# Down projection of a Strassen-Winograd MLP: five fixed chunks of row pairs replaced by a sliding band

**Trace summary.** One profiled execution on the slowest core, in us unless ns is written; L12 is line 12 of the kernel. 1 busy time (PEld: TensorE's weight loads), 2 busy tenths in 40 slices (PEclk: granted clock), 3 DMA queues, 4 the chain that ended last, 5 costly groups with the idle time before them and its releaser, 6 DMA issues.

```text
span 2808.6 us, 45767 instructions
## 1 busy us (share of the span) xinstructions
PE 2649.6 (94%) x19211; PEld 2577.4 (92%) x19211; DVE 1734.0 (62%) x2367; ACT 1101.8 (39%) x1548; POOL 636.0 (23%) x343
## 2 busy tenths in 40 slices
PE   5899999999999899959999999999999897988989
PEld 5899999998888899959999999999999897988978
DVE  6845444422213632387777777777777787888987
ACT  4233455443334522243333333333333434344443
POOL 3633232222222333201010111101011221222221
PEclk8999999999999999979999999999999999999999
DMA  6322222222223174224344434434444534344243
GB/s 198 83 65 75 70 68 78 72 75 72 60 66 109 52 206 115 62 54 120 105 128 119 129 105 120 119 106 122 119 133 108 182 122 148 95 134 135 91 133 115
DMA packets 446438, 299.64 MB, mean 107 GB/s; under 512 B 16368, under 2 KB 435932, under 8 KB 445660
## 3 DMA queue, kind: packets, MB, share of 16 engines
q1 hardware_dynamic: 429604, 283.42, 35.7%
q10 hardware_dynamic: 16632, 13.31, 1.5%
HBM read 252.83 MB, written 43.87 MB: 106 GB/s over the span
## 4 chain that ended last, share of the span: by engine, by line
PE 82%; DVE 9%; DMA 3%; ACT 3%; issue 1%; SPq 0%; ACTq 0%; POOL 0%; DVEq 0%
PE pair L703 81%; DMA stage<-glu_spill 3%; DVE scratch L1552 1%; DVE dx_lo L1544 1%; ACT scratch L1087 1%; DVE scratch L1544 1%; ACT L1087 1%; ACT dx_hi L1087 1%; DVE f_lo L1544 1%; DVE xtok L1552 1%; PE pair L912 1%; DVE xq L1552 0%; DVE xT_half L1544 0%; DVE gx_lo L1544 0%; PE pair L734 0%
## 5 line engine op out<-in xcount | busy, mean ns | idle before, releaser
L703 PE MATMUL pair<-gx_hi,f_hi 128*128 128x288 f32 x2464 | 732.1, 297 | 31.8 <-DVE gx_lo L1544 31.8
L703 PE MATMUL pair<-gx_lo,f_hi 128*128 128x288 f32 x2464 | 729.0, 296 | 0.0
L703 PE MATMUL pair<-gx_hi,f_lo 128*128 128x288 f32 x2464 | 726.5, 295 | 0.0
L621 POOL TENSOR_TENSOR w_lo<-raw,w_hi 128x1024 fp32r<-128x1024 f32 x138 | 344.0, 2495 | 778.5 <-ACT w_hi L1087 777.8
L703 PE MATMUL pair<-h_hi,w_hi 128*128 128x288 f32 x2208 | 487.9, 303 | 20.3 <-DVE h_lo L1544 19.2
L1087 ACT ACTIVATE f_hi<-f_raw 128x1024 fp32r<-128x1024 f32 (+2 forms) x336 | 294.5, 877 | 528.5 <-PE pair L703 518.8
L703 PEld LDWEIGHTS pair<-gx_hi,f_hi 128*128 128x128 f32 x2464 | 463.9, 188 | 33.7 <-issue 33.7
L703 PE MATMUL pair<-h_lo,w_hi 128*128 128x288 f32 x2208 | 475.4, 297 | 0.0
L703 PE MATMUL pair<-h_hi,w_lo 128*128 128x288 f32 x2208 | 475.0, 297 | 0.0
L703 PEld LDWEIGHTS pair<-gx_hi,f_lo 128*128 128x128 f32 x2464 | 466.2, 189 | 0.0
L703 PEld LDWEIGHTS pair<-gx_lo,f_hi 128*128 128x128 f32 x2464 | 464.8, 189 | 0.0
(11 more groups left out here) (209 smaller groups left out, 3109.7 us busy)
## 6 DMA issues: line engine op xcount, KB each, us to landing
raw<-in_w_in_dram SPq DMA_DIRECT2D x52, 1024.0 KB, 5.6
f_raw<-in_w_gate_dram SPq DMA_DIRECT2D x44, 1024.0 KB, 5.8
f_raw<-in_w_up_dram SPq DMA_DIRECT2D x44, 1024.0 KB, 9.1
f_raw<-in_w_down_dram SPq DMA_DIRECT2D x48, 512.0 KB, 5.0
f_raw<-in_w_down_dram SPq DMA_DIRECT2D x32, 640.0 KB, 6.8
raw<-in_w_out_dram SPq DMA_DIRECT2D x16, 1024.0 KB, 6.1
stage<-glu_spill SPq DMA_DIRECT2D x21, 576.0 KB, 5.1
stage<-glu_spill SPq DMA_DIRECT2D x14, 720.0 KB, 6.5
```

The lines of the kernel that those rows point to most:

```text
L621: pool.tensor_tensor(lo, src, hi.bitcast(F32), ALU.subtract).then_inc(S["lo_done"], 1)
L703: return nc.tensor.matmul(out, lhsT, rhs, start=start, stop=stop, **kw)
```

**Timings so far.**

| what | value |
|---|---|
| time, median of three runs | 2811.56 us (2810.4 to 2812.43) |
| the profiled execution | 2810.29 us, span 2808.6 us |
| mean granted TensorE clock | 0.976 |
| TensorE busy over the span | 94% |
| VectorE, ScalarE, GpSimd busy | 62%, 39%, 23% |
| DMA | 299.64 MB, mean 107 GB/s |

**Reference program.**

```python
D_MODEL = 2048
D_FF = 5632
...
    x = x + jnp.concatenate([ya, yb, yc, yd], axis=-1) @ pr['w_out']
    h2 = _rms(x, pr['ln2'])
    x = x + (jax.nn.silu(h2 @ pr['w_gate']) * (h2 @ pr['w_up'])) @ pr['w_down']
```

**Modification.**

- The 22 row pairs enter and leave one by one. Pair m is used by the eight units FIRST[m] to FIRST[m]+7 of the down stage, and unit t makes output unit t modulo 8 from all the pairs in the band then (2 to 6). There are 38 down units; products times pairs stay the same, 1232.
- The activation blocks are combined and split once, in the gate stage, and stored as high and low parts (`glu_spill` has room for both). They are loaded into six slots, both parts of all seven blocks of a pair at once.
- The combinations of the activations (`combine_glu`) and all low parts of the weights move from GpSimd to VectorE; GpSimd has no work in the MLP.
- Sums of result banks are kept in `acc`, six partial blocks of each output unit. On the first visit ScalarE copies the banks, later VectorE adds banks, three of the four times two banks in one instruction. The final combination comes in the last eight units, and the residual is loaded (`x_back`) and added once, in the third visit.
- In the down stage product 5 comes ahead of product 4.

```diff
 POS = range(7)
+IN_FIRST = (0, 1, 2, 3, 4, 5, 6)
+IN_SECOND = (0, 1, 2, 3, 5, 4, 6)
 UG = FF // P
-CHUNK_PAIRS = (5, 5, 4, 4, 4)
-CHUNK_AT = (0, 5, 10, 14, 18)
-NC = len(CHUNK_PAIRS)
 UD = KT // 2
-U_ALL = UG + NC * UD
+FIRST = (0, 0, 1, 2, 4, 6, 9, 10, 11, 12, 13, 15, 18, 19, 20, 21, 22, 24, 30, 30, 30, 30)
+SLOTS = 6
+U_ALL = UG + FIRST[-1] + UD
 LAST_C = U_ALL - UD
 PRODUCTS = 7 * U_ALL
-POOL_LO = (0, 5)
-def by_pool(u, p):
...
+PLACE = (0, 4, 3, 5, 1, 2, 6)
+def at_step(s):
+    u, i = divmod(s, 7)
+    return u, (IN_FIRST if u < UG else IN_SECOND)[i]
+def step_of(u, p):
+    return 7 * u + (IN_FIRST if u < UG else IN_SECOND).index(p)
+def window_of(u):
+    t = u - UG
+    inside = [m for m, f in enumerate(FIRST) if f <= t < f + UD]
+    return inside[0], inside[-1] + 1
 def pairs_of(u):
-    return 8 if u < UG else CHUNK_PAIRS[chunk_of(u)]
+    return 8 if u < UG else window_of(u)[1] - window_of(u)[0]
 def banks_of(u):
@@ -181,17 +185,18 @@
     return None
-def chunk_after(u):
-    if u >= UG - 1 and (u - (UG - 1)) % UD == 0 and u < LAST_C:
-        return (u - (UG - 1)) // UD
-    return None
...
-            def load_stage(c, p):
-                i, j0, n = 7 * c + p, CHUNK_AT[c], CHUNK_PAIRS[c]
...
+                sp.wait_ge(S["in_hi"], 14 + j + 1)
+                sp.dma_start(glu_dram[j, 0], glu_hi[:, :, :].bitcast(F32)).then_inc(S["glu_spilled"], 16)
+                sp.wait_ge(S["in_lo"], 14 + j + 1)
+                sp.dma_start(glu_dram[j, 1], glu_lo[:, :, :].bitcast(F32)).then_inc(S["glu_spilled"], 16)
+            def load_pair(m):
+                if m < SLOTS:
+                    sp.wait_ge(S["f_used"], 7 * (UG - 1) + min(2 * m + 1, 7))
+                    sp.wait_ge(S["glu_spilled"], 32 * (m + 1 if m < 4 else UG // 2))
+                else:
+                    sp.wait_ge(S["f_used"], 7 * (UG + FIRST[m - SLOTS] + UD))
+                for i, dst in enumerate((dx_hi, dx_lo)):
+                    sp.dma_start(dst[m % SLOTS][:, :, :].bitcast(F32), glu_dram[m, i]).then_inc(S[f"rows_loaded{m % SLOTS}"], 16)
+            def load_x(v):
+                if v > 0:
+                    sp.wait_ge(S["x_made"], 40 + v)
+                sp.dma_start(x_back[:, :, :].rearrange("p (k t) n -> p k (t n)", k=2),
+                             xT_dram[2 * v:2 * v + 2].rearrange("k p t -> p k t")).then_inc(S["xT_loaded"], 16)
...
             for u in range(U_ALL):
-                c = chunk_after(u)
-                if c is None:
...
+                if u == UG - 1:
+                    load_pair(0)
+                    load_pair(1)
+                next_unit(u)
+                if u == UG - 1:
+                    load_pair(2)
+                    load_pair(3)
                 if u < UG and u % 2 == 1:
                     spill_glu(u // 2)
-                if u == UG - 1:
-                    sp.wait_ge(S["f_used"], 7 * UG)
...
+                if u == UG:
+                    load_pair(4)
+                    load_pair(5)
+                for m in range(SLOTS, UG // 2):
+                    if UG + FIRST[m - SLOTS] + UD - 1 == u:
+                        load_pair(m)
+                if 0 <= u - UG - 2 * UD + 1 < UD:
+                    load_x(u - UG - 2 * UD + 1)
...
-            def lo_ahead(s):
-                u, p = divmod(s + 2, 7)
...
-            def product(u, p):
-                s, n, v = 7 * u + p, pairs_of(u), before_in_banks(u)
-                if v is not None:
+            def product(s):
+                u, p = at_step(s)
+                n, v = pairs_of(u), before_in_banks(u)
+                if v is not None and v < UG:
                     if p == 0:
                         pe.wait_ge(S["x_taken"], v + 1)
                     elif p < 4:
                         pe.wait_ge(S["u_evac"], 5 * v + (1, 4, 5)[p - 1])
-                if p == 4:
-                    pe.wait_ge(S["u_evac"], 5 * u + 2)
...
+                elif v is not None and p < 4:
+                    name, value = read_of(v, 3 if p < 2 else 4)
+                    pe.wait_ge(S[name], value)
+                    if p == 1 and v < UG + UD:
+                        pe.wait_ge(S["u_evac"], 5 * UG + v - UG + 1)
+                if u < UG:
+                    if p == 4:
+                        pe.wait_ge(S["u_evac"], 5 * u + 2)
+                    elif p == 5:
+                        pe.wait_ge(S["banks_copied"], u + 1)
+                    elif p == 6:
+                        pe.wait_ge(S["u_evac"], 5 * u + 3)
+                elif p > 3:
+                    name, value = read_of(u, 1 if p == 5 else 2)
+                    pe.wait_ge(S[name], value)
                 if u == 1 and p == 2:
                     pe.wait_ge(S["rstd_ready"], 2)
-                if u < UG:
-                    x_hi, x_lo = gx_hi[:, 6 - p], gx_lo[:, 6 - p]
...
+                pe.wait_ge(S["lo_by_dve"], s + 1)
                 wh, wl, dst = f_hi[s % 3], f_lo[s % 3], psum_of(u, BANK_OF[p])
                 for j in range(n):
                     if u == 0 and j % 4 == 0:
                         pe.wait_ge(S["in_lo"], 2 * p + j // 4 + 1)
+                    if u < UG:
+                        x_hi, x_lo = gx_hi[:, 6 - p, j, :], gx_lo[:, 6 - p, j, :]
+                    else:
+                        m = window_of(u)[0] + j
+                        if p == 0 and FIRST[m] == u - UG:
+                            pe.wait_ge(S[f"rows_loaded{m % SLOTS}"], (16 if m % SLOTS < 5 else 0) + 32 * (m // SLOTS + 1))
+                        x_hi, x_lo = dx_hi[m % SLOTS][:, PLACE[p], :], dx_lo[m % SLOTS][:, PLACE[p], :]
                     for q, (w, x) in enumerate(((wh, x_hi), (wh, x_lo), (wl, x_hi))):
-                        m = mm(dst, w[:, j * P:(j + 1) * P], x[:, j, :], p < 4 and j == 0 and q == 0,
+                        m = mm(dst, w[:, j * P:(j + 1) * P], x, p < 4 and j == 0 and q == 0,
                                j == n - 1 and q == 2, skip_group_check=p > 3)
                 m.then_inc(S["f_used"], 1)
...
-            def d_hi_slot(c, p, u):
-                i, n = 7 * c + p, CHUNK_PAIRS[c]
-                act.wait_ge(S[f"stage{i % 2}_loaded"], 16 * (i // 2 + 1))
-                act.wait_ge(S["f_used"], 7 * u + p + 1)
-                own.tell(fn(dx_hi[p][:, 0:n, :], stage[i % 2][:, 0:n, :], ACT.Copy), "in_hi")
+            def glu_hi_of(j):
+                act.wait_ge(S["t_made"], 4 * j + 4)
+                if j > 0:
+                    act.wait_ge(S["glu_spilled"], 32 * j)
+                own.tell(fn(glu_hi[:, :, :], glu_t[:, 1:8, :], ACT.Copy), "in_hi")
...
+            def first_visit(u, p):
+                dst = acc[u - UG]
+                if p in (0, 3, 5, 6):
+                    act.wait_ge(S["f_used"], step_of(u, p) + 1)
+                    if p == 0:
+                        copied = fn(dst[:, 4, :], psum_of(u, X), ACT.Copy)
+                    elif p == 3:
+                        copied = fn(dst[:, 3:6:2, :], psum_two(u, Z), ACT.Copy)
+                    elif p == 5:
+                        copied = fn(dst[:, 0, :], psum_of(u, X), ACT.Copy)
+                    else:
+                        copied = fn(dst[:, 1:3, :], psum_two(u, Z), ACT.Copy)
+                    own.tell(copied, "banks_copied")
...
-            def d_lo_slot(c, p):
-                i, n = 7 * c + p, CHUNK_PAIRS[c]
-                dve.wait_ge(S["in_hi"], 14 + i + 1)
-                own.tell(tt(dx_lo[p][:, 0:n, :], stage[i % 2][:, 0:n, :], dx_hi[p][:, 0:n, :].bitcast(F32), ALU.subtract),
-                         "in_lo")
+            def combine_glu(j):
+                dve.wait_ge(S["glu_ready"], 2 * j + 2)
+                b12, b11, b22, b21, t1, t2, t3, t4 = [glu_t[:, i, :] for i in range(8)]
+                own.tell(tt(t1, b12, b11, ALU.subtract), "t_made")
+                own.tell(tt(t3, b22, b12, ALU.subtract), "t_made")
+                dve.wait_ge(S["t_made"], 4 * j + 1)
+                own.tell(tt(t2, b22, t1, ALU.subtract), "t_made")
+                dve.wait_ge(S["t_made"], 4 * j + 3)
+                own.tell(tt(t4, b21, t2, ALU.subtract), "t_made")
+            def glu_lo_of(j):
+                dve.wait_ge(S["in_hi"], 14 + j + 1)
+                own.tell(tt(glu_lo[:, :, :], glu_t[:, 1:8, :], glu_hi[:, :, :].bitcast(F32), ALU.subtract), "in_lo")
             def take(u, p, dst, x):
@@ -2074,73 +2113,94 @@
             def evacuate_unit(u, p):
-                first, second = slice(0, HT), slice(HT, TOK)
-                if u >= UG:
-                    v = (u - UG) % UD
-                    x1, x2 = xT_tile(2 * v), xT_tile(2 * v + 1)
                 if p == 1:
-                    dve.wait_ge(S["p1_ready"], u + 1)
+                    dve.wait_ge(S["banks_copied"], u + 1)
                     take(u, p, u2_sb[:, :], p1_sb[:, :])
                 elif p == 2:
                     dve.wait_ge(S["u_evac"], 5 * u + 1)
                     take(u, p, q5_sb[:, :], u2_sb[:, :])
                 elif p == 3:
```

(203 more changed lines are left out.)

49 lines of the change are left out of this document (11 added, 38 removed).

**After the run.** The kernel now needs 1.1% less time.

The changed kernel takes 2780.54 us (median of four runs, 2776.99 to 2784.09), the kernel before 2810.98 us: 0.9889 of it (95% interval 0.9877 to 0.9902), so 30 us less, where 51 us less were predicted. The profiled execution is one of the slower two; its span is 2782.2 us.

What follows compares the result with a forecast made beforehand. TensorE was taken to bound both MLP stages. The down stage's 491 us of matmuls plus 41 (18 VectorE, 8 first pairs, 10 reloads, 5 clock) gave 532, 51 less; 2811.6 - 51 = 2760 us, range 2740 to 2783.

Steps and rivals of the forecast that it cites:

- The stands at the changes of chunk: Down stage: staged rows and their split come late, engines idle 68.4 us and 39.7 us, partly at once; the band removes this.
- The start of the stage: Down stage, first pairs: 8 us put on top of the 491 us of matmuls.
- 10 us for reloading pairs: Down stage: reloading pairs of 2 MB behind weights on one queue costs 10 us.
- 18 us for VectorE in short units and the last six: Down stage, units of two or three pairs and last six with final sums: VectorE needs TensorE's time or more, 18 us.
- 420 matmuls in a window of four pairs: Down stage before, window without chunk change: 420 matmuls, not full pace, because VectorE is busy 53 us of 60.
- The durations it used: Down stage, four pairs: VectorE 11 x 0.685, one add 0.45, three estimated 0.75, 10.2 us against TensorE's 11.2.
- The gate stage: Gate and up stage: VectorE gains 4.4 us per two units with 12 free; none expected on the path, at most a few us.
- The way to a slower kernel: Gate stage: VectorE's new 97 us delay TensorE's low parts and show in full, about 2857 us; slower 0.04.
- The clock: Down stage: a lower clock after waits costs 5 us.
- the missing 92 us: Down stage before: 583 us against 491 at full pace; put down to chunk changes and VectorE's load at four pairs.

**Why the prediction had the direction right and the gain too high.**

**What brought the time down, and what took half of it back.** The kernel before lost 65 us at the four changes of chunk: with the reloading and splitting of the blocks for chunks 2 to 5 left out of it, it took 2745.0 us against 2810.1. The change removes these stands, and it should have gained nearly as much. It gained 30 us, since it made a new stand: `x_back`, the block of the residual, has one buffer and is requested behind a wait for the unit's end and behind the 2 MB of a new row pair. VectorE, which has its next sums and low parts behind that add in its program, stood 29.2 us for it, TensorE 25.1 us, and with the clock that was lost on top this cost 37 us: with the request alone moved ahead the kernel took 2743.3 us against 2780.5. With `x_back` requested as late as in the change but ahead of the pair it took 2753.2 us, so 27 of the 37 us were the pair ahead of the block and 10 us the late request (31.6 and 5.6 us by the matmuls of the stretch). With the residual left out altogether it took 2744.9 us, so nothing more is to be had from that block.

**The stands at the changes of chunk: right in kind.** The prediction said that staged rows and their split came late there and that the band ends this. Both stand. The start of the stage was put at 8 us and cost 12.3 us (17.6 before); in its first 24 us the DMA was busy all the time, at 394 GB/s:

```profile
2216.50:2240.00 23.50, 19.18 (x117) 18.11 (x116) 17.08 (x32) 12.29 (x24) 0.00 (x0) 0.85 1.00 394
```

The Trainium skill, DMA: Bandwidth & Descriptors, section Specifications, gives 435 GB/s as the ceiling of the fabric. The mean of 394 GB/s is near it; single slices of one us in this stretch come out at up to 468 GB/s, above that figure, and here the trace decides.

**"10 us for reloading pairs": the step that failed.** The reloading of pairs cost some 47 us: the 37 us by way of `x_back`, and 10 us in stands around 2340 us (3 us) and 2660 us (8 us), where TensorE waits by way of VectorE for weights (`f_raw`) that land late, as the chain shows at the latter place:

```profile
2656.50 0.38 SPq L555
2656.89 0.04 issue
2656.93 9.02 DMA f_raw<-in_w_down_dram
2665.95 0.02 issue
2665.97 0.82 DVE s_buf L1568
```

Pairs were asked for near these weights at both places: at the first, two together at 2327 us and one at 2338 us, with the weights at 2335 and 2347 us; at the second, one 6 us ahead of the weights and one 2 us behind. That these 10 us are the pairs' doing is argued from this; no run left pairs out there.

The prediction had pairs wait behind weights on the one queue, at 10 us without a row for it. It was the other way round: small blocks and weights that are needed soon waited for pairs. It did not follow the order of the queue, which transfer stands behind which wait and which large transfer, and it did not name the residual's return at all. Over the stretch from 2460 to 2600 us bandwidth was not short: it moved 207 GB/s with the request moved and 178 without. But in the 8.6 us in which a block was waited for, the DMA was at a share of 0.88 and 344 GB/s, and then idle for 5 us; so its place in the burst decided. Around 2340 us the DMA was full for longer, 15 us at 389 GB/s, and there bandwidth itself may be the limit.

The Trainium skill, DMA: Bandwidth & Descriptors, section Anatomy of one DMA — SWDGE (gpsimd) path, says that a semaphore wait happens on the issuing sequencer, before the transfer is handed over (the section is on transfers that GpSimd issues; here SyncE issues them). This case agrees: the blocks that stood behind such a wait in the program cost 6 to 10 us in all against the ones asked for ahead of it.

**"18 us for VectorE in short units and the last six": wrong, about nothing in the last units.** In the last eight units, sums included, TensorE ran at full pace (155 and 156 matmuls in 20 us) with VectorE busy 18.7 of 20 us. The prediction had read 420 matmuls in a window of four pairs as VectorE's limit; that window held the beginning of a change of chunk. Cut in steps of 20 us, the old kernel too shows 153 matmuls between the changes, VectorE busy 18.6 of 20 us. The durations it used were fair: 0.686 us for 512 columns and 0.750 us for two banks at once (estimated 0.75), 10.2 us per unit of 11.2. A busy share of over 90% did not delay anything there. The program makes the low parts two products ahead; that this is what gave the room was not tried. The units of two and three pairs lie in the stands of the start and of 2660 us, which are counted above. VectorE's part in these is not split off; at 2660 us the chain goes for 9.0 us through the weights' transfer and for 1.8 us through VectorE.

**The gate stage: right.** VectorE took on 4.1 us per two units (four sums and a split of 2.25 us) and TensorE still made 452 or 453 matmuls in 60 us. The way to a slower kernel, 97 us of this in full on the path, did not happen.

**The clock: the right kind, too small.** The 5 us were meant for the whole stage; behind `x_back` alone it was 12 us, from stands of up to 7 us. Windows of 20 us with long stands have a granted clock down to 0.83 of full speed, a mean of time at 2.4 and at 1.2 GHz; in the windows from 2440 and from 2560 us, in which TensorE worked through, it is 1.00.

The Trainium skill, TensorE: Matmul & The Clock Gate, section What's actually happening, says that the clock falls to 1.2 GHz when TensorE has been idle, and comes back after sustained work; these windows agree.

**A term that was left out: the transposes of the result.** Between the products of the last eight units TensorE transposes the result. The prediction counted products alone and called the missing 92 us "of two kinds", but these transposes are in both kernels. From 2690 to 2770 us after the change TensorE is busy without a break; the 554 products there are worth 73 us at 0.132 us each, so the 60 transposes took some 7 us, an estimate:

```profile
L1074 PE MATMUL pair<-ident,acc x60: 270/272/273, 2704.2 to 2768.2; 128*128 128x128 f32 x48, 128*64 128x128 f32 x12
```

**In sum**, 51 us were predicted and 30 came. The down stage was to take 532 us and took 556 in the profiled execution. That is 37 us more for pair reloads (47 in place of 10, the clock behind `x_back` within), 4 us more at the start and 7 us for the transposes, against 18 us less for VectorE and 5 us less for the clock as a term of its own: 557 us. The profiled execution is 4 us above the median, so the median is 20 us above the forecast. It lies within the range of 2740 to 2783 us by 2.5 us, and that is in part luck: 48 us that were missing from the sum met 23 us that were too much in it.

**What to carry to other kernels.**

When reloads move to one queue, write down its order beside the time at which each transfer is needed: a small block that an engine needs soon goes ahead of waits for free buffers and ahead of transfers of megabytes, and two moved lines were worth 37 us here. Read an engine's limit in windows shorter than the phases of the kernel; a window that holds a bit of a stand looks like saturation. And count the clock with each repeated stand: here it added half again to the waits (25 us of waiting, 37 us lost).

**What the runs showed of the hardware.**

VectorE's instructions on two SBUF tensors took longer where GpSimd worked beside them. The fourth weight sum, 1024 columns from two SBUF tensors, ran beside `combine_glu` of GpSimd in every second unit of the gate stage before (ns min/median/max):

```profile
L1544 DVE TENSOR_TENSOR s_buf<-f_raw,s_buf x27: 1218/1839/1839, 1502.9 to 2085.3; 128x1024 f32<-128x1024 f32 x27
L1544 DVE TENSOR_TENSOR s_buf<-f_raw x27: 1217/1217/1220, 1510.6 to 2093.0; 128x1024 f32<-128x1024 f32 x27
```

With GpSimd idle after the change it takes 1.218 us each time. In the down stage one add of 288 columns took 1.35 us on average before (x40), against 0.46 us for one of the same size after:

```profile
L1544 DVE TENSOR_TENSOR xT_half<-xT_half,glu 128x288 f32<-128x288 f32 x40 | 54.1, 1353 | 1.4
```

```profile
L1568 DVE TENSOR_TENSOR acc<-acc 128x288 f32<-128x288 f32 x16 | 7.3, 458 | 0.6
```

In the same stage of the kernel before, another add of this size on `xT_half` (x80) took 0.463 us on average, so size and tensor alone do not explain it. Two of the slow ones, and the low parts that GpSimd was making beside them:

```profile
2260.59 1.35 DVE L1544 TENSOR_TENSOR xT_half<-xT_half,glu 128x288 f32<-128x288 f32 x1
2273.63 1.87 DVE L1544 TENSOR_TENSOR xT_half<-xT_half,glu 128x288 f32<-128x288 f32 x1
```

```profile
2259.62 2.00 POOL L675 TENSOR_TENSOR f_lo<-f_raw,f_hi 128x640 fp32r<-128x640 f32 x1 [2.44 <-ACT f_hi L1087]
2273.62 1.57 POOL L675 TENSOR_TENSOR f_lo<-f_raw,f_hi 128x640 fp32r<-128x640 f32 x1 [2.18 <-ACT f_hi L1087]
```

Both adds end 0.3 us behind the end of GpSimd's instruction, though one began 1 us after it and the other with it. No run took GpSimd's low parts out alone.

The Trainium skill, SBUF — State Buffer, section SBUF: two separate sides, calls the port pair that both engines share an exclusive lock, held for a whole instruction; these durations agree with it.
